# Choosing expert rows by groups of four, and placing two experts' results with one product

**Profiler page.** One profiled execution on the slowest core, in us unless ns is written; L12 is line 12 of the kernel. 1 busy time (PEld: TensorE's weight loads), 2 busy tenths in 40 slices (PEclk: granted clock), 3 DMA queues, 4 the chain that ended last, 5 costly groups with the idle time before them and its releaser, 6 DMA issues.

```text
span 1106.7 us, 16406 instructions
## 1 busy us (share of the span) xinstructions
PE 1070.9 (97%) x6806; PEld 551.1 (50%) x6806; DVE 356.4 (32%) x817; ACT 266.7 (24%) x537; POOL 38.3 (3%) x86
## 2 busy tenths in 40 slices
PE   8999999999898999999999999999999999999995
PEld 4444455557655554566544844444444444444442
DVE  0179623234655645203216311212121121202122
ACT  2431122234435520013401111212112121212121
POOL 2000100000000000100000100000000000000000
PEclk9999999999999999999999999999999999999998
DMA  8012320211122150553333899999999999999970
GB/s 277 24 61 76 115 77 2 78 49 49 60 77 84 72 191 1 179 238 120 154 124 119 341 401 422 422 420 421 420 420 406 420 416 417 418 412 421 409 302 9
DMA packets 51229, 252.41 MB, mean 228 GB/s; under 512 B 5329, under 2 KB 6481, under 8 KB 26321
## 3 DMA queue, kind: packets, MB, share of 16 engines
q1 hardware_dynamic: 47616, 246.05, 56.0%
q0 software_dynamic: 2304, 4.20, 1.0%
q10 hardware_dynamic: 1232, 1.07, 0.3%
HBM read 249.21 MB, written 6.29 MB: 231 GB/s over the span
## 4 chain that ended last, share of the span: by engine, by line
PE 53%; issue 4%; DVE 1%; ACT 0%; POOL 0%; POOLq 0%; ACTq 0%; DVEq 0%
PE cpair L1973 19%; PE bank L1983 9%; PE tpair L1996 6%; PE bank L2042 3%; PE bank L1805 2%; PE bank L1785 2%; PE bank L1961 2%; PE tpair L1805 1%; PE bank L1778 1%; PE cpair L1805 1%; PE tpair L1785 1%; PE cpair L1785 1%; PE cpair L1887 1%; PE tpair L1827 1%; PE bank L2020 1%
## 5 line engine op out<-in xcount | busy, mean ns | idle before, releaser
L1973 PE MATMUL cpair<-ring,xgT 128*64 128x512 f32 x496 | 130.7, 592 | 0.0
L2398 DVE COPY hT<-bank 128x256 f32<-128x256 f32 x32 | 13.6, 425 | 330.2 <-PE bank L1962 330.2
L1973 PEld LDWEIGHTS cpair<-ring,xgT 128*64 128x64 f32 x496 | 41.8, 137 | 70.4 <-issue 70.3
L1996 PEld LDWEIGHTS tpair<-sel,xgt 128*128 128x128 f32 x256 | 60.9, 328 | 10.7 <-issue 10.6
L2198 ACT ACTIVATE hs<-cpair 64x512 f32<-64x512 f32 x32 | 18.9, 589 | 188.8 <-PE cpair L1973 188.8
L1996 PE MATMUL tpair<-sel,xgt 128*128 128x128 f32 x256 | 64.0, 404 | 0.0
L922 PE MATMUL bank<-xT,ring 128*128 128x512 f32 x128 | 60.9, 606 | 0.0
L365 PE MATMUL bank<-xT,ring 128*128 128x512 f32 x112 | 48.5, 593 | 0.0
L1983 PE MATMUL bank<-ring,hT 128*64 128x512 f32 x208 | 47.8, 598 | 0.0
L2204 ACT ACTIVATE ye<-bank 128x512 f32<-128x512 f32 x32 | 19.0, 593 | 111.9 <-PE bank L1983 111.9
L2042 PE MATMUL bank<-ye,combT 64*128 64x512 f32 x128 | 41.7, 629 | 0.7 <-ACT ye L2204 0.7
(11 more groups left out here) (425 smaller groups left out, 1759.0 us busy)
## 6 DMA issues: line engine op xcount, KB each, us to landing
ring<-in_w_exp_gate SPq DMA_DIRECT2D x31, 1024.0 KB, 9.9
ring<-in_w_exp_up SPq DMA_DIRECT2D x31, 1024.0 KB, 9.9
ring<-in_w_exp_down SPq DMA_DIRECT2D x26, 1024.0 KB, 9.9
ring<-in_w_in SPq DMA_DIRECT2D x6, 2048.0 KB, 8.1
ring<-in_w_mem_kv SPq DMA_DIRECT2D x4, 2048.0 KB, 10.0
xT<-in_w_exp_down SPq DMA_DIRECT2D x7, 1024.0 KB, 10.8
avq<-in_w_exp_down SPq DMA_DIRECT2D x7, 1024.0 KB, 9.8
mixT<-in_w_exp_gate SPq DMA_DIRECT2D x6, 1024.0 KB, 11.2
```

The costliest lines, as they stand in the source:

```text
L1973: last = nc.tensor.matmul(bank[b][m * CAP:(m + 1) * CAP, :], x(h, j), w(m, h)[:, j * DE:(j + 1) * DE], start=(k == 0), stop=(k == KT - 1))
L1996: last = nc.tensor.matmul(tpair[:, h, k * P:(k + 1) * P], xgt[:, g % 2, h * 512 + k:(h + 1) * 512:KT // 2], sel[:, :, :].rearrange("p e c ...
```

**Old kernel.**

| | before |
|---|---|
| median time | 1109.55 us |
| the profiled execution: its time, its span | 1108.49 us, 1106.7 us |
| PE busy in the span | 1070.9 us (97%) |
| PE busy, 660 to 1080 us | 30.00 of every 30 us |
| granted TensorE clock, 660 to 1080 us | 1.00 |
| granted TensorE clock, 630 to 660 us and 1080 to 1107 us | 0.94 and 0.82 |
| DMA share in windows of 30 us, 660 to 1050 us | 1.00 to 1.02 |
| bytes moved in those windows | 407 to 422 GB/s |
| DMA share, 630 to 660 us, 1050 to 1080 us | 0.90, 0.72 |
| first `chosen` product, first gate product | 628.55 us, 632.38 us |

**Computes.**

```python
# route: the best group of each token, then the best two of its four experts
g_best = jnp.argmax(grp, axis=-1)
_, e_idx = lax.top_k(jnp.where(in_grp, sel, NEG_INF), TOP_K)
...
def expert_block(args):              # rows of one expert
    xb, e = args
    h = jax.nn.silu(xb @ w_gate[e]) * (xb @ w_up[e])     # 1024 -> 512
    return h @ w_down[e]                                 # 512 -> 1024
...
y = jax.ops.segment_sum(y * row_gate[:, None], row_tok, num_segments=N + 1)[:N]
...
x = layer_norm(DEEPNORM_ALPHA * x + y.reshape(B, S, D), ln_g[l, 2], ln_b[l, 2])
```

**Modification.**

`sel` and `xgT` now hold a group's four experts. `chosen(g, r)` makes half of the columns' blocks for all four, with products of 256 moving columns; round 0 and round 1 stand around the down products of a group's third expert. The results of two experts are laid side by side in the partitions of `ye`, so that one product of 128 rows for each half of the columns places both. For that the down products of an odd expert write their halves to exchanged partitions, and ScalarE copies each expert's result in two parts (the last expert's second part is VectorE's). `hT`, `selg` and the PSUM region of the turned `selg` have one buffer and no longer two. The gate values move out of the kept tile, into a place that a weight piece takes later, and are stored in DRAM for the path that isn't taken here.

```diff
-                    def chosen(p):
-                        g = 2 * p // EPG
-                        pe.wait_ge(sel_done, 2 * p + 2)
+                    def chosen(g, r):
+                        pe.wait_ge(sel_done, EPG * (g + 1))
                         pe.wait_ge(xg_here[g % 2], 16 * (g // 2 + 1))
-                        if p:
-                            pe.wait_ge(x_read, 2 * p)
-                        for h in range(2):
-                            for k in range(KT // 2):
-                                last = nc.tensor.matmul(tpair[:, h, k * P:(k + 1) * P],
-                                                        xgt[:, g % 2, h * 512 + k:(h + 1) * 512:KT // 2],
+                        for b in range(2):
+                            n = 4 * g + 2 * r + b
+                            if n >= 2:
+                                pe.wait_ge(x_read, n - 1)
+                            for i in range(2):
+                                k = 2 * b + i
+                                last = nc.tensor.matmul(tpair[:, b, i * EPG * CAP:(i + 1) * EPG * CAP],
+                                                        xgt[:, g % 2, r * 512 + k:(r + 1) * 512:KT // 2],
                                                         sel[:, :, :].rearrange("p e c -> p (e c)"), start=True, stop=True)
                             last.then_inc(x_full, 1)
...
-                    def combined(e):
-                        i, g = e % EPG, e // EPG
-                        pe.wait_ge(y_read, e + 1)
-                        pe.wait_ge(comb_read, e + 1)
+                    def combined(p):
+                        i, g = p % 2, p // 2
+                        pe.wait_ge(y_read, 4 * p + 4)
+                        pe.wait_ge(comb_read, 2 * p + 2)
                         if i == 0 and g:
                             pe.wait_ge(square_done, 2 * g)
                         for h in range(2):
-                            last = nc.tensor.matmul(bank[6 + h][:, :], combT[half[h], e % 2, :], ye[half[h], e % 2, :],
-                                                    start=(i == 0), stop=(i == EPG - 1))
+                            last = nc.tensor.matmul(bank[6 + h][:, :], combT[:, h, :], ye[:, h, :],
+                                                    start=(i == 0), stop=(i == 1))
                         last.then_inc(c_done, 1)
...
-                    chosen(0)
+                    chosen(0, 0)
+                    chosen(0, 1)
                     for e in range(NE):
                         gate_up(e, 0)
                         gate_up(e, 1)
                         if e:
                             placing_turned(e - 1)
                             hidden(e - 1)
-                        if e >= 2:
-                            combined(e - 2)
-                        if e % 2 and e < LAST:
-                            chosen((e + 1) // 2)
+                        if e % 2 and e >= 3:
+                            combined(e // 2 - 1)
+                        ends = e % EPG == EPG - 1 and e < LAST
+                        if ends:
+                            chosen(e // EPG + 1, 0)
                         if e:
                             down(e - 1)
+                        if ends:
+                            chosen(e // EPG + 1, 1)
                     placing_turned(LAST)
                     hidden(LAST)
-                    combined(LAST - 1)
                     down(LAST)
-                    combined(LAST)
+                    combined(pairs - 1)
...
                     def rows_read(e):                              # ScalarE
                         act.wait_ge(w_read, read_at[e, DN, 1])
                         if e >= 2:
-                            act.wait_ge(c_done, e - 1)
-                        nc.scalar.activation(ye[:, e % 2, :], bank[5][:, :], ACT.Copy).then_inc(y_read, 1)
+                            act.wait_ge(c_done, e // 2)
+                        for h in range(1 if e == LAST else 2):
+                            s = half[h ^ e % 2]
+                            nc.scalar.activation(ye[s, h, :], bank[5][s, :], ACT.Copy).then_inc(y_read, 1)
```

More of the change, by code:

```diff
@@ L1392, in hybrid_decoder_trunk @@
         stats = lists_at[:, 964:964 + 12 * NT].rearrange("p (t h i) -> p t h i", t=NT, h=2)
[L1393 to L1397, removed]
+        vals = lists_at[:, 1100:1356].rearrange("p (t f e) -> p t f e", t=NT, f=2)
+        kept = sb("kept", [P, 112])
+        tok_of, caps = kept[:, 0:32].rearrange("p (t g) -> p t g", t=NT), kept[:, 32:96]
+        place, place2, half_off = kept[:, 96:100], kept[:, 100:104], kept[:, 104:105]
+        gates_kept = nc.dram_tensor("gates_kept", (P, NT, NE), F32, kind="Internal").ap()
         gtok = sb("gtok", [P, NGRP], I32)
@@ L1486, in hybrid_decoder_trunk @@
             from_last = sB("from_last", [P, NGRP])
+            slots = sB("slots", [P, P])
             before = sB("before", [P, P])
@@ L1502, in hybrid_decoder_trunk @@
             oh_done, vals_done, table_full, tabs_done = sem("oh_done"), sem("vals_done"), sem("table_full"), sem("tabs_done")
-            more_known = sem("more_known")
+            more_known, gates_out = sem("more_known"), sem("gates_out")
         extra = sb("extra", [P, HALF])
@@ L1517, in hybrid_decoder_trunk @@
         tokc, gatec = blkones[:, 8:9].bitcast(I32), blkones[:, 28:32]
-        xgT = sb("xgT", [P, KT, 2, CAP])
+        xgT = sb("xgT", [P, KT, EPG, CAP])
         hs = sb("hs", [P, DE])
         hb, sil = hs[0:CAP, :], hs[CAP:P, :]
-        hT = sb("hT", [P, 2, FT, CAP])
+        hT = sb("hT", [P, FT, CAP])
         ye = sb("ye", [P, 2, DE])
-        sel = sb("sel", [P, 2, CAP])
-        selg = sb("selg", [P, 2, P])
+        sel = sb("sel", [P, EPG, CAP])
+        selg = sb("selg", [P, P])
         combT = sb("combT", [P, 2, P])
@@ L1554, in hybrid_decoder_trunk @@
         zt = [places[9 + t // 2][:, (t % 2) * D:(t % 2 + 1) * D] for t in range(NT)]
+        f_gates = sem("f_gates")
+        gates_back = places[8][:, 1100:1100 + NT * NE].rearrange("p (t e) -> p t e", t=NT)
         stats2 = places[8][:, 1024:1024 + 12].rearrange("p (h i) -> p h i", h=2)
@@ L1560, in block_of, with further_blocks @@
                 eng.wait_ge(out_rows[s], 16 * NGRP // 2)
-        def further_blocks(eng, body, after):
+        def further_blocks(eng, body, after, before=None):
             eng.wait_ge(more_known, 1)
@@ L1568, in further_blocks @@
                 block_of(eng)
+                if before:
+                    before()
                 with eng.Fori(1, n + 1) as blk:
@@ L1630, in experts @@
                     load_piece(sp, NPL - 3)
+                    sp.wait_ge(vals_done, 1)
+                    sp.dma_start(gates_kept, vals[:, :, 1, :]).then_inc(gates_out, 16)
                     sp.wait_ge(tabs_done, 1)
@@ L1633, in experts @@
                     sp.wait_ge(more_known, 1)
+                    sp.wait_ge(gates_out, 16)
                     load_piece(sp, NPL - 1)
@@ L1639, in experts, with before @@
                         load_piece(sp, n)
+                    def before():
+                        sp.dma_start(gates_back, gates_kept).then_inc(f_gates, 16)
                     def body(blk):
@@ L1659, in after @@
                         sp.wait_ge(f_done, 16 * NT)
-                    further_blocks(sp, body, after)
+                    further_blocks(sp, body, after, before)
                     block_of(sp)
@@ L1683, in routing @@
                                          allow_small_or_imprecise_dtypes=True))
-                    link(pool, pool.iota(caps[:, :], pattern=[[0, 2], [1, CAP]], base=1, channel_multiplier=0,
+                    link(pool, pool.iota(caps[:, :], pattern=[[1, CAP]], base=1, channel_multiplier=0,
                                          allow_small_or_imprecise_dtypes=True))
@@ L1976, in gate_up_terms, with down_terms @@
                         return last
-                    def down_terms(ht, w, h):
+                    def down_terms(ht, w, h, odd=0):
                         for j in range(FT // 2):
@@ L1982, in down_terms @@
                                 o = j * D + m * 512
-                                last = nc.tensor.matmul(bank[5][m * CAP:(m + 1) * CAP, :], ht[:, k, :],
+                                last = nc.tensor.matmul(bank[5][half[m ^ odd], :], ht[:, k, :],
                                                         w(2, h)[:, o:o + 512], start=(k == 0), stop=(k == FT - 1))
                         return last
-                    def chosen(p):
-                        g = 2 * p // EPG
-                        pe.wait_ge(sel_done, 2 * p + 2)
+                    def chosen(g, r):
+                        pe.wait_ge(sel_done, EPG * (g + 1))
                         pe.wait_ge(xg_here[g % 2], 16 * (g // 2 + 1))
-                        if p:
-                            pe.wait_ge(x_read, 2 * p)
-                        for h in range(2):
-                            for k in range(KT // 2):
```

(88 more changed lines are left out.)

**Forecast.** TensorE bounds the kernel, the weight stream close behind: its work shrinks by about 24 us, but the stream caps the gain, so 1109.5 - 14.6 = 1095 us, range 1091 to 1099 us; faster by over 0.2% had chance 0.93.

**Effect.** The edit cost 4.1% of the run time.

The changed kernel takes 1154.97 us (median of four runs, 1153.47 to 1156.66), against 1109.37 us before (four runs): ratio 1.041, 95% interval 1.039 to 1.043. It is 45.6 us slower.

What follows compares the result with a forecast made beforehand.

Steps and rivals of the forecast that it cites:

- the even steps: Steps of even experts lose their placing products, but down products then wait for the copy of hT: only 0.3 us back.
- The rival that was named: Gaps between weight pieces halve the clock for the last group: +41 us, about 1136 us; chance of slower 0.04.
- Choosing: Choosing products halve from 256 to 128 records: 32 us less at 0.25 us each, some 19 if loads aren't hidden.
- An odd step: Placing a pair takes four 128-row records in succession, 1.7 us per pair, so this step grows by about 0.7 us.
- Together a group: TensorE's work in the expert stage: 32 us less for choosing, +7 us for placing, so about 24 us less.
- The weight stream's cap: At the last weight pieces TensorE has 14.7 us of slack and DMA is full, so the gain stops near 15 us.

**Why the prediction was wrong.**

**The direction.** The forecast was 1095 us, some 15 us faster; the kernel took 1154.97 us. The step that failed is the one that priced the even steps. It said that the even steps (an expert with an even number) lose their placing products and that the down products then wait for VectorE's copy of hT, the turned hidden rows, which ends 0.3 us earlier than they used to start. The copy's time was read from the kernel before, in a step 4g + 2 (the third expert of group g) in which VectorE had long been free, and taken over as if VectorE would be free again. In those steps the copy of hT is queued on VectorE behind the layer norm of the group before, and the change, by giving selg (the table that TensorE turns for the placing products) one buffer, let that layer norm start only 6.6 us ahead of the copy (719.3 and 725.9 us). In the kernel before it started about 15 us ahead, and the copy came at 780.47 us:

```profile
765.72 0.69 DVE L2418 SCALAR_TENSOR_TENSOR xgt<-xgt,bank 128x512 f32<-128x512 f32 x1
```

The two kernels' text shows it: on VectorE `placing(n)`, which fills selg, now waits for the transpose of the filling just before it, where it used to wait for the one before that, and `finished`, the layer norm, follows `placing` in the queue. The prediction counted TensorE's work and the weight stream and didn't follow VectorE's order.

**The main cause** of the measured outcome is this late layer norm, held up by the single selg buffer. TensorE stands still 6.7 to 7.05 us in seven groups, 47.5 us, and then runs some products at the half clock. With the layer norm put ahead of the filling of selg, and nothing else changed, the kernel took 1097.45 us, which is inside the forecast 1091 to 1099 us; with two selg buffers and the order left alone it took 1098.93 us; the kernel before with one selg buffer alone took 1163.53 us against 1110.37 us. The Trainium skill says, in "PSUM — Partial Sum Buffer", section "Engine vs sequencer instructions", that the queues of ScalarE and VectorE are strict FIFO; the trace agrees, with a copy that was ready at 719.7 us and ran at 725.91 us behind work that it doesn't depend on.

**The sum of the loss**, between the changed kernel and the one with the layer norm ahead: the waits, 47.5 - 7 x 0.52 = 43.8 us. The half clock, taken from the stretch between the down products and the next group's choosing (16.8 us less a wait of 0.4, against 13.5 us at full clock, and so on for each group): 2.0 to 3.0 us each, 18 us in all. The short waits at choosing, 1 us. Less the 5.9 us of waits for weights that the stall hides. That makes 56.9 us; the medians differ by 57.5 us. The two traces differ by 59.0 us, but 3.4 us of that stand ahead of the first choosing product (632.09 against 628.74 us), in the part of the kernel that the layer norm's place doesn't touch, so 55.7 us are left for the expert stage.

The 18 us are real in this trace, but most of them are not to be had alone. With unread products run in each long wait the clock stayed up behind it, and the kernel took 1165.37 us, because the store and the gather of rows behind the late layer norm then held the choosing products (six waits, 19.5 us). Only the last group, behind which nothing is gathered, got its share back (2.7 us from the down products to the next placing).

**The rival that was named** was another: the half clock through gaps between weight pieces, to about 1136 us. The clock did fall, to 0.50 in each of the seven long waits, but in gaps that VectorE made. With the layer norm ahead, waits for pieces of up to 2.1 us left the granted clock at 1.00 in every window of 30 us from 630 to 1080 us. The Trainium skill says in "TensorE: Matmul & The Clock Gate", section "What's actually happening", that the throttled state is the default and activity releases it; the windows at 722 us (0.50, nothing run) and 732 us (0.98, after products) agree.

**The terms that can be checked on the kernel with the layer norm ahead:**

- Choosing, forecast at 32 us less, 4.0 us a group, with the stationary load hidden behind 256 columns: it is hidden. Two rounds take 1.95 + 2.17 us and the down products between them 0.1 us more than usual, 4.22 us against 7.86 us before, so 3.6 us less per group.
- An even step, forecast at 0.3 us less: from the turning of selg to the down products 1.79 us against 2.12 us. Right, once VectorE is free for the copy.
- An odd step, forecast at 0.7 us more: from the turning of selg to what follows the placing products it is 3.12 and 3.02 us against 2.11 us, so 1.0 and 0.9 us. The four wide placing records take 1.8 us as forecast; the narrow ones had begun while the last transposes ran (763.53 and 763.65 us).
- Together a group takes 55.8 us against 58.1 us, 2.35 us less (3.1 forecast, 32 - 7 = 25 us over eight groups, which the prediction rounds to 24), and seven such periods 16.5 us.
- The weight stream's cap, forecast at a gain near 15 us: it was there, with 5.9 us of waits, and the gain is 12.9 us (1110.37 - 1097.45). It held the gain 2 us lower than forecast: the last four issues began at 1058.64 us, against 1056.74 us in the kernel before. The stream was already 2 us late at its start: the piece that waits for the store of the gate values is issued at 630.58 us, against 628.62 us before. That the one makes the other is not shown; it was not tried alone.

**What to carry to other kernels.**

When a change takes a buffer away to make room, follow the wait that it moves into the producer's queue, and list all that is queued behind it on that engine: the cost falls on the first thing there that the critical engine needs, here a copy of 0.4 us, and in the kernel before with one selg buffer a copy on ScalarE, not the buffer's own consumer. Price each kind of step in a loop with a period (here four), above all the one that holds the long rare work. If a stall can't be avoided, put the rare work ahead of the instruction that has to wait: that brought back 57.5 us here without a byte of memory. And before a wait is filled with other work, look for what else hangs on the thing waited for: it may hold the engine again a step later.

**What the runs showed of the hardware.**

- In seven waits of 6.7 to 7.05 us the granted clock fell to 0.50 between 1.3 and 4.2 us after the last product, and it stayed there for 4.1 to 5.7 us of full work after the wait. In the kernel with the layer norm ahead, with waits of at most 2.1 us, it stayed at 1.00. With unread products in the long waits there were six other waits of 3.0 to 3.6 us: four brought the half clock and two didn't.
- Keeping TensorE busy with unread products (52 records in 6.07 us) kept the clock at full through the down products behind a wait of the same length, and gained nothing in six of seven groups, since what the wait stood for was also needed further on; in the seventh it gained 2.7 us.
- Stationary loads of strided rows take 0.33 us each as records, but hidden behind 256 moving columns they let a record pass every 0.26 us ((1.95 + 2.17) / 16), about what they took behind 128 columns (3.93 / 16 = 0.25 us).
- Storing and gathering 128 rows by indirect DMA took 8.4 us each (medians in the kernel before; 7.1 and 7.8 us in the changed one) while the weights streamed at about 420 GB/s, so a row buffer was in use again only 16 to 17 us after its layer norm.
